# Second mixer of a two-block layer: gate rows between the near steps, taps and gate columns moved, three weight buffers in the recurrence, head states taken up later

### What does this kernel compute?

```python
def hybrid_mixer(hn, w_in, ...):
    proj = jnp.matmul(hn, w_in)
    a_qk, a_v, a_o, a_gates, b_q, b_k, b_v, b_r, b_lr = jnp.split(proj, idx, axis=-1)
    # half A: a gated recurrence (mLSTM), forward and backward, 4 heads
    qk = jax.nn.silu(dwconv3(a_qk, mlstm_conv_w, mlstm_conv_b))
    q_a, k_a, v_a = ...
    i_fw, f_fw, i_bw, f_bw = jnp.split(a_gates + mlstm_gate_b, 4, axis=-1)
    h_fw = mlstm_chunkwise(q_a, k_a, v_a, i_fw, log_sigmoid(f_fw))
    h_bw = flip(mlstm_chunkwise(flip(q_a), ..., flip(log_sigmoid(f_bw))))
    y_a = jax.nn.sigmoid(a_o) * head_rms_norm(h_fw + h_bw, mlstm_norm)
    # half B: gated linear attention, forward and backward, 4 heads
    o_fw = gla_chunkwise(q_b, k_b, v_b, la_fw)
    o_bw = flip(gla_chunkwise(flip(q_b), ..., flip(la_bw)))
    y_b = jax.nn.silu(b_r) * head_rms_norm(o_fw + o_bw, gla_norm)
    return jnp.matmul(jnp.concatenate([y_a, y_b], axis=-1), w_out)
```

### What was edited?

On VectorE the two functions for the gate rows become three parts, run after near steps 0, 1 and 2 of the first pair instead of after step 3; on ScalarE the copy of the stack row moves to follow near step 2, and the gate columns follow decay level 0 instead of 3. The convolution tiles are scaled before the levels and after levels 1 and 3 (3 and 5 before), and the taps move with them. WT gets a third buffer. A head's state sums are copied with one signal for each PSUM bank, its denominators, scaled states and sum come one to two steps later, and gate reading, root, SiLUs, transposes and gating of half B's output move by one or two steps. Two of the transposes go to other PSUM banks.

```diff
-        WT = put("WT", [P, 2, 2, T], F32, R + 36 * KB)
+        WT = put("WT", [P, 3, 2, T], F32, R + 32 * KB)
...
-        TBANK = (7, 7, 7, 7, 4, 5, 6, 7)
+        TBANK = (7, 0, 1, 7, 4, 5, 6, 7)
...
             def lstm_mix(n):
-                if j == 0 and h:
-                    pe.wait_ge(s_num, h)
                 for d in range(2):
                     pe.wait_ge(s_sw, 2 * n + d + 1)
                     tiles = range(j, NT) if d == 0 else range(0, j + 1)
+                    if j == 0 and h and d:
+                        pe.wait_ge(s_num, 3 * h)
                     for i in tiles:
                         m = NT * d + i
+                        if j == 0 and h and d == 0 and i in (0, 3):
+                            pe.wait_ge(s_num, 3 * h - 2 + i // 3)
...
             def turn_output(n):
-                    if n:
-                        pe.wait_ge(s_yg, n)
+                    if n == 1:
+                        pe.wait_ge(s_bcc, 2 * H2)
+                    if n == 3:
+                        pe.wait_ge(s_yg, 1)
...
             for n in range(NT * H2 + 1):
-                if n < 6:
+                if n < 3:
                     output_gate(n)
+                if 4 <= n < 7:
+                    output_gate(n - 1)
...
-                if 8 <= n < 12:
-                    turn_output(n - 8)
+                if 10 <= n < 14:
+                    turn_output(n - 10)
...
             for n in range(NT):
                 far_copied(n)
                 near_copied(n)
+                if n == 2:
+                    stack_row()
...
             heads_out(0)
-            stack_row()
             sums_copied(1)
+            conv_first_tap(0)
             keys_copied(1)
-            taps = {0: (0,), 1: (1,), 4: (2,), 6: (3,)}
+            taps = {0: (1,), 3: (2,), 5: (3,)}
             for l in range(NL):
                 decay_step(1, l)
                 for m in taps.get(l, ()):
                     conv_first_tap(m)
-                if l == 3:
+                if l == 0:
                     gate_columns()
...
                 if n and n % NT == 0:
                     for b, c in ((0, 3), (1, 3), (2, 2)):
-                        ins = A(NUM[:, 3 * b:3 * b + c, :].rearrange("p q c -> p (q c)"),
-                                PS[:, 4 + b, 0:c * (DV + 1)], ACT.Copy)
-                    ins.then_inc(s_num, 1)
-                if n % NT == 1 and n > 1:
+                        A(NUM[:, 3 * b:3 * b + c, :].rearrange("p q c -> p (q c)"),
+                          PS[:, 4 + b, 0:c * (DV + 1)], ACT.Copy).then_inc(s_num, 1)
+                if n % NT == 2 and n > NT:
                     scaled_states(n // NT - 1)
-                if n == 6:
+                if n == 7:
                     act.wait_ge(s_ybq, 1)
...
-                if 10 <= n < 14:
-                    high_gated(range(n - 10, n - 9))
+                if 12 <= n < 16:
+                    high_gated(range(n - 12, n - 11))
...
+            def gate_rows(part):
+                if part == 0:
+                    dve.wait_ge(s_rw8, 1)
...
+                if part == 1:
...
+                if part == 2:
...
             for n in range(NT):
                 near_summed(n)
-            gate_sums()
+                if n < NT - 1:
+                    gate_rows(n)
             gate_low(2)
             gate_low(3)
-            gate_maxima()
             conv_scaled(0)
+            conv_scaled(1)
             cumulated(2)
             cumulated(3)
-            conv_scaled(1)
...
-            scaled, tapped = {3: (2,), 5: (3,)}, {1: (0,), 2: (1,), 5: (2,), 7: (3,)}
+            scaled, tapped = {1: (2,), 3: (3,)}, {0: (1,), 4: (2,), 6: (3,)}
             distance(1, 0)
             distance(1, 1)
+            conv_tapped(0)
...
             def exponents(n):
-                if n >= 2:
-                    dve.wait_ge(s_mo, n - 1)
+                if n >= 3:
+                    dve.wait_ge(s_mo, n - 2)
...
             for n in range(NT * H2 + 1):
-                if n in (3, 6):
-                    gate_read(n // 3 + 1)
+                if n in (3, 7):
+                    gate_read(n // 4 + 2)
...
-                    if n % NT == 0:
+                    if n % NT == 1 and n > NT:
                         state_out(n // NT - 1)
-                    if n % NT == 1 and n > 1:
+                    if n % NT == 3 and n > NT:
                         state_sum(n // NT - 1)
...
-                if n == 7:
+                if n == 8:
                     dve.wait_ge(s_gn, 1)
                     V_.reciprocal(BSS, BSS).then_inc(s_bsr, 1)
-                if 9 <= n < 13:
-                    yb_gated(range(n - 9, n - 8))
+                if 11 <= n < 15:
+                    yb_gated(range(n - 11, n - 10))
+            state_out(H2 - 1)
             state_sum(H2 - 1)
```

More of the change, by code:

```diff
@@ L812, in lstm_mix @@
                     tiles = range(j, NT) if d == 0 else range(0, j + 1)
+                    if j == 0 and h and d:
+                        pe.wait_ge(s_num, 3 * h)
                     for i in tiles:
                         m = NT * d + i
+                        if j == 0 and h and d == 0 and i in (0, 3):
+                            pe.wait_ge(s_num, 3 * h - 2 + i // 3)
                         first = j == (0 if d == 0 else i) and m % 3 == 0
-                        ins = nc.tensor.matmul(state_bank(d, i), WT[:, n % 2, d, tokens(i)], VA[:, j, h, :],
+                        ins = nc.tensor.matmul(state_bank(d, i), WT[:, n % 3, d, tokens(i)], VA[:, j, h, :],
                                                start=first, stop=(j == NT - 1), skip_group_check=True)
@@ L838, in turn_output @@
                     pe.wait_ge(s_brr, H2)
-                    if n:
-                        pe.wait_ge(s_yg, n)
+                    if n == 1:
+                        pe.wait_ge(s_bcc, 2 * H2)
+                    if n == 3:
+                        pe.wait_ge(s_yg, 1)
                 else:
                     pe.wait_ge(s_ym, n - H2 + 1)
-                    pe.wait_ge(s_num, H2)
+                    pe.wait_ge(s_num, 3 * H2)
                     pe.wait_ge(s_yg, H2)
@@ L859, in _ @@
                     lstm_mix(n - 1)
-                if 8 <= n < 12:
-                    turn_output(n - 8)
+                if 10 <= n < 14:
+                    turn_output(n - 10)
             pe.wait_ge(s_sw, 2 * NT * H2)
             pe.wait_ge(s_bcc, 2 * H2)
+            pe.wait_ge(s_yg, H2)
             u0 = UNITS["wo2"][0]
@@ L1242, in _ @@
                         if off.stop > off.start:
-                            A(WT[:, n % 2, d, off], STAB[h % 2][:, d, off], ACT.Exp, bias=c)
-                        A(WT[:, n % 2, d, tokens(j)], WT[:, n % 2, d, tokens(j)], ACT.Exp).then_inc(s_w, 1)
+                            A(WT[:, n % 3, d, off], STAB[h % 2][:, d, off], ACT.Exp, bias=c)
+                        A(WT[:, n % 3, d, tokens(j)], WT[:, n % 3, d, tokens(j)], ACT.Exp).then_inc(s_w, 1)
                     if j == 2 and h < H2 - 1:
@@ L1531, in _ @@
             CF, CB, MF, MB = STK[rows, :], ROW[1], *MROWS
[L1533 to L1546, removed]
+            def gate_rows(part):
+                if part == 0:
+                    dve.wait_ge(s_rw8, 1)
+                    link(V_.scalar_tensor_tensor(LF, ROW[1], 0.0, ROW[2], ALU.min, ALU.subtract))
+                    V_.tensor_tensor_scan(B, LF, LF, 0.0, ALU.add, ALU.min)
+                if part == 1:
+                    link(V_.tensor_tensor_scan(BRV[:, ::-1], LF[:, ::-1], LF[:, ::-1], 0.0, ALU.add, ALU.min))
+                    V_.tensor_tensor(CF, IG, B, ALU.subtract)
+                    V_.tensor_tensor(CB, IG, BRV, ALU.subtract).then_inc(s_gabs, 1)
+                if part == 2:
+                    dve.wait_ge(s_gabs, 2)
+                    V_.tensor_tensor_scan(MF, CF, CF, 0.0, ALU.max, ALU.max)
+                    link(V_.tensor_tensor_scan(MB[:, ::-1], CB[:, ::-1], CB[:, ::-1], 0.0, ALU.max, ALU.max))
+                    V_.tensor_tensor(STK[64:72, :], B, MF, ALU.add)
+                    V_.tensor_tensor(STK[96:104, :], BRV, MB, ALU.add).then_inc(s_stkd, 1)
             def key_projected(name, n):
@@ L1697, in exponents @@
                     dve.wait_ge(s_bcc, 2 * h + 2)
-                if n >= 2:
-                    dve.wait_ge(s_mo, n - 1)
+                if n >= 3:
+                    dve.wait_ge(s_mo, n - 2)
                 for d in range(2):
                     c = CG[:, j, d, h + H2 * d:h + H2 * d + 1]
-                    V_.scalar_tensor_tensor(WT[:, n % 2, d, tokens(j)], STAB[h % 2][:, d, tokens(j)], c, NEG[:, d, :],
+                    V_.scalar_tensor_tensor(WT[:, n % 3, d, tokens(j)], STAB[h % 2][:, d, tokens(j)], c, NEG[:, d, :],
                                             ALU.add, ALU.add).then_inc(s_ad, 1)
@@ L1710, in weighted @@
                     c = slice(j * P, T) if d == 0 else slice(0, (j + 1) * P)
-                    w = WT[:, n % 2, d, c]
+                    w = WT[:, n % 3, d, c]
```

(2 more changed lines are left out.)

### Where does the old version spend its time?

The page is one execution under the profiler, slowest core; times in us unless marked ns, Lnnn a source line. Parts: engine busy times, 40 slices in busy tenths (PEclk is TensorE's granted clock), DMA queues, the critical chain, the costliest instruction groups (busy, mean ns, idle before and its releaser), DMA issues.

```text
span 1427.4 us, 15810 instructions
## 1 busy us (share of the span) xinstructions
PE 1327.6 (93%) x6260; PEld 1059.3 (74%) x6260; DVE 706.3 (49%) x913; ACT 367.3 (26%) x644; POOL 778.8 (55%) x475
## 2 busy tenths in 40 slices
PE   3999996999999999999999979988879999999994
PEld 2776775778888888887877857656768888888883
DVE  7562545575444442123867683555388744440004
ACT  3114333222111111012246352353322211120000
POOL 6453334386666656667665334030619866656662
PEclk7999998999999999999999989968989999999997
DMA  5221111223332323233332111100303323223321
GB/s 215 74 89 50 55 48 42 89 89 93 100 101 91 104 67 117 90 111 105 104 92 82 46 58 60 45 1 1 118 28 120 102 90 103 89 82 92 96 85 59
DMA packets 35417, 117.17 MB, mean 82 GB/s; under 512 B 3944, under 2 KB 4456, under 8 KB 35216
## 3 DMA queue, kind: packets, MB, share of 16 engines
q1 hardware_dynamic: 34848, 115.18, 25.6%
q10 hardware_dynamic: 496, 0.98, 0.2%
HBM read 114.05 MB, written 2.10 MB: 81 GB/s over the span
## 4 chain that ended last, share of the span: by engine, by line
PE 85%; DVE 10%; ACT 3%; issue 2%; DMA 0%; DVEq 0%; ACTq 0%
PE PS L397 26%; PE PS L398 25%; PE PS L399 25%; DVE ACC L1304 2%; PE PS L816 2%; PE PS L500 2%; PE PS L520 1%; PE PS L800 1%; PE PS L717 1%; DVE LVS L1604 1%; DVE GL L1294 1%; PE PS L511 1%; PE PS L450 1%; DVE SG L1511 1%; DVE TMP L1588 1%
## 5 line engine op out<-in xcount | busy, mean ns | idle before, releaser
L356 POOL TENSOR_SCALAR WH<-RAW 128x1024 fp32r<-128x1024 f32 (+1 forms) x227 | 241.0, 1062 | 546.2 <-DMA RAW<-in_w 545.9
L359 POOL TENSOR_TENSOR WL<-RAW,WH 128x1024 fp32r<-128x1024 f32 (+1 forms) x227 | 516.9, 2277 | 18.9
L397 PE MATMUL PS<-AH,WH 128*128 128x512 f32 x928 | 373.1, 402 | 35.1 <-DVE AL L1294 24.1
L398 PE MATMUL PS<-AL,WH 128*128 128x512 f32 x928 | 364.8, 393 | 0.0
L399 PE MATMUL PS<-AH,WL 128*128 128x512 f32 x928 | 364.6, 393 | 0.0
L397 PEld LDWEIGHTS PS<-AH,WH 128*128 128x128 f32 x928 | 176.0, 190 | 91.1 <-issue 35.8
L399 PEld LDWEIGHTS PS<-AH,WL 128*128 128x128 f32 x928 | 176.3, 190 | 37.8
L398 PEld LDWEIGHTS PS<-AL,WH 128*128 128x128 f32 x928 | 176.4, 190 | 36.6 <-issue 1.9
L398 PE MATMUL PS<-SL,WH 128*128 128x512 f32 x352 | 136.9, 389 | 0.0
L399 PE MATMUL PS<-SH,WL 128*128 128x512 f32 x352 | 136.9, 389 | 0.0
L397 PE MATMUL PS<-SH,WH 128*128 128x512 f32 x352 | 136.9, 389 | 0.0
(11 more groups left out here) (267 smaller groups left out, 1788.0 us busy)
## 6 DMA issues: line engine op xcount, KB each, us to landing
RAW<-in_w SPq DMA_DIRECT2D x163, 512.0 KB, 3.5
RAW<-in_w SPq DMA_DIRECT2D x32, 384.0 KB, 3.0
RAW<-in_w SPq DMA_DIRECT2D x32, 320.0 KB, 2.8
X<-in_x SPq DMA_DIRECT2D x4, 512.0 KB, 7.3
BT<-in_bias SPq DMA_DIRECT2D x1, 2048.0 KB, 13.8
out<-X SPq DMA_DIRECT2D x8, 256.0 KB, 2.2
PIN<-in_p ACTq DMA_DIRECT2D x1, 512.0 KB, 3.5
LM<-in_masks ACTq DMA_DIRECT2D x1, 224.0 KB, 2.7
```

Source lines behind the costliest of these rows:

```text
L356: nc.gpsimd.tensor_scalar(WH[:, slot, 0:width], RAW[:, slot, 0:width], 1.0, 1.0, ALU.mult, ALU.mult).then_inc(s_hi, 1)
L359: nc.gpsimd.tensor_tensor(WL[:, slot, 0:width], RAW[:, slot, 0:width], WH[:, slot, 0:width].bitcast(F32), ALU.subtract).then_inc(s_split, 1)
L397: nc.tensor.matmul(o, lh, rh, start=start, stop=False)
L398: nc.tensor.matmul(o, lh, rl, start=False, stop=False)
```

### How fast was the old version?

| what | value |
|---|---|
| time, median of 3 runs | 1430.85 us (1424.56 to 1431.78) |
| the profiled execution's own time | 1429.42 us |
| span of its profile | 1427.4 us |
| mean granted TensorE clock | 0.957 of full speed |
| busy: TensorE, VectorE, ScalarE, GpSimd | 1327.6, 706.3, 367.3, 778.8 us |
| chain that ended last: TensorE, VectorE, ScalarE | 85%, 10%, 3% |

### What was expected?

TensorE was taken to carry most of the chain that ended last, so only closing gaps in its second-mixer stream counts. Savings of 5.5 + 17.5 = 23 us gave 1408 us, range 1398 to 1419.

### What happened to the run time?

The edit saved 1.8% of the run time.

The changed kernel takes 1404.64 us (median of 5 runs, 1402.83 to 1411.67) against 1430.85 us (median of 5, 1424.56 to 1433.38) before. The ratio is 0.9822, with a 95% interval of 0.9800 to 0.9844: 26 us less, 1.8%. The profile after is of the run that took 1411.67 us, the longest of the five; its span is 1409.7 us.

The account below looks back on a forecast made before the run.

Parts of the forecast that it names:

- 5.5 us ahead of the recurrence: Second mixer, before the recurrence: earlier gate columns and convolution tile scaling let the value product start some 5.5 us earlier.
- 17.5 us in it: Recurrence: the ten steps up to the output product shrink from 59 to 41 us, saving about 17.5 us.
- the later sums: Recurrence: the head's sums come later, off the chain; mixes waited 11.7 us for weights behind them. No separate saving given.
- the third weight buffer: Recurrence: with three weight buffers VectorE no longer waits for the last mix but one. No separate saving given.
- Ten steps: Seventh score product to output product: 3.4 us per step plus some 7 us of other work, 41 us.
- an allowance of half a microsecond: Recurrence: saving put at about 17.5 us, allowing for the clock staying low in places.
- TensorE's wait for the gate columns: Ahead of the recurrence: the 5.0 us wait should vanish with the columns written after decay level 0.
- its wait for the fourth convolution tile: Ahead of the recurrence: the 5.2 us wait moves rather than vanishes, as TensorE arrives earlier and three taps remain.
- The gate rows: Between near steps: they fill VectorE's idle time but alone bring nothing, held by TensorE's key and query units.
- The feared case: Recurrence: NUM copies held until later head sums finish stall every head and keep the clock low; 1440 us, slower 0.02.

### Why was the prediction right, and where it was not?

The forecast was 1408 us (1398 to 1419), the sum of 5.5 us ahead of the recurrence and 17.5 us in it. Measured were 1404.64 us, against 1430.85 before, and in the trace 6.3 and 18.8 us.

**The main cause.** Most of the gain, the 18.8 us in the recurrence, comes from taking a finished head's sums up later: its denominators and sum on VectorE and its scaled states on ScalarE. With these three put back where they stood, and all else of the change kept, the recurrence took 84.7 us instead of 68.7 and the kernel 1419.57 us instead of 1404.64; three profiles of the full change's recurrence code gave 68.7, 69.1 and 73.5 us. VectorE works through its instructions in order. With the sums early it stood up to 7.3 us behind ScalarE's copy of a finished head's sums (up to 4.1 us in the kernel before), then ran the sum, while TensorE waited for the next steps' weights: TensorE's idle time in the recurrence is 14.8 us before, 18.5 us with the sums put back, 5.5 us after. With the sums put back, 11.5 us of its waits for weights end behind a sum and 6.9 behind denominators. The longest, 7.58 us, stands behind a sum that took 8.5 us with its squares instead of 1.8, while GpSimd worked.

**Half of the gain is clock, and part of that is luck.** Of the 18.8 us, 9.2 are gaps closed; 9.6 come from the granted clock, 0.77 of full speed in the recurrence before and 0.92 after. In the trace after the change the clock falls from 2.4 to 1.2 GHz behind a short wait: a score product takes 1.12 us ahead of it and 2.07 us behind a mix that waited 1.39 us, and the mean granted clock of the 10.2 us from that mix on is 0.56. The Trainium skill, TensorE: Matmul & The Clock Gate, in the section HAM oscillation — how this bites in real kernels, describes a kernel in which each wait lets the clock fall, so that the work behind it starts slowly every time. The trace agrees that the clock falls at waits, with 0.59 in a 20 us stretch with two of them before and 0.88 in the same stretch after; but not each time, as a wait of 1.39 us at the same step, in a run that took back only the changes ahead of the recurrence, left it at 1.00 over 10 us. Nor does the clock follow the idle time from one profile of this recurrence code to the next: 8.7 us idle at 0.95, 5.5 at 0.92, 5.3 at 0.84.

**The step that was wrong.** For the recurrence the prediction named two things, the later sums and, first, the third weight buffer, with which VectorE would no longer wait for the last mix but one. That wait is real, 18.6 us of VectorE's time in the recurrence before, but it was not what held TensorE.

```profile
DVE WT L1702 <- PE PS L816: 18.6, 8, 3.7
DVE COL L1718 <- ACT NUM L1253: 10.0, 3, 4.1
```

The second row, VectorE's wait for the copied sums, is the shorter one and stands where the gain was. With two buffers and all else changed the recurrence took 71.9 us and the kernel 1409.63 us, with a ratio to the kernel before of 0.9853 (0.9826 to 0.9881) against 0.9822 (0.9800 to 0.9844) for the whole change. The buffer's 3.2 us lie within the spread of the same code, and the runs do not show that it is worth anything. The longest wait in a list need not be the one that counts.

**The size in the recurrence.** Ten steps, from the seventh score product to the output product, were put at 41 us and took 41.5 (59.0 before). The estimate took VectorE's and ScalarE's work per step, and VectorE is nearly full in part of that stretch after the change, 19.4 of 20 us between 940 and 960; over the ten steps it is busy 34.7 of 41.5 us and TensorE 36.2. That the size fits to half a microsecond is luck in part: the same code took 41.9 and 46.3 us for these steps in two other profiles, with VectorE busy 34.7 and 34.4 us. TensorE's clock there was 0.87, 0.93 and 0.75, and for the clock the sum had no term beyond an allowance of half a microsecond.

**Ahead of the recurrence.** The forecast was that TensorE's wait for the gate columns would vanish and its wait for the fourth convolution tile only move, and that the value product would start some 5.5 us earlier. The traces show the waits so: 5.0 us for the gate columns became none, 5.2 us for the tile became 5.8, and the value product starts 6.3 us earlier after the turned stack. The size has two parts: the waits give 4.5 us, and 1.8 us come from products that ran at half speed behind the first wait (0.63 us each instead of 0.39) and no longer do, which the forecast did not have. The early columns need the early tile: with early columns but the tile scaled as late as before, TensorE waited 10.7 us for that tile and the stretch shrank by 1.4 us instead of 6.3. The early tile alone was not tried. One detail was off: two taps, not the three that were named, stand ahead of that tile's scaling on VectorE.

**The gate rows.** Their move was said to bring nothing, since TensorE's key and query units hold what follows. The stage from the first near step to the turned stack took 40.7 us before and 41.6 after, and 41.6 in a run with the gate rows in their old place; with them in the new place another run shows 40.7.

**The feared case**, copies of the sums held back until late sums are done and 1440 us, did not come: TensorE waits for no copy, and its mixes wait 5.1 us in all for weights, in two waits. The larger, 3.67 us, stands before the very last mix, behind the third head's sum.

**What stays open.** How the 16 us of the early sums divide between the wait for the copy, the sum and its collision with GpSimd. With only the denominators put back early the recurrence took 76.6 us and the kernel 1416.54 us; but TensorE's idle time did not grow, only its clock fell, and the clock alone moved the same recurrence code between 68.7 and 73.5 us in two profiles. What sets the clock within one code was not tried; the 73.5 us come from another chip than the 69.1. The changes ahead of the recurrence are worth 6.3 us in the trace, but with them alone taken back the kernel took 1416.95 us, 12 us more; no trace shows where the difference lies.

### What carries over to other kernels?

On an engine that runs its instructions in order, work that nobody waits for soon must not stand, with its own wait in front, ahead of work that the bottleneck needs next; moving it one or two steps back was worth 16 us here, while for another buffer no gain beyond the spread was shown. When two waits follow each other on one engine, look which producer is last after the first is gone: curing one alone moved the wait, 5.2 to 10.7 us, and left 1.4 us. Compare stretches between the same instructions, not only whole times, when a part is worth a few us: the runs of one kernel here spread by 9 to 13 us.

### What did the runs show of the hardware that was not expected?

A wait of TensorE can cost more than its length, and not always the same: a mix that waited 1.39 us was followed by a score product of 2.07 us in the changed kernel, and by one of 1.12 us at the same step in a run that took back only the changes ahead of the recurrence. Two profiles with the same recurrence code differ by 4.8 us (68.7 and 73.5), with TensorE idle for 5.5 and 5.3 us, so by the clock alone, 0.92 and 0.84.

Some VectorE instructions take several times as long while GpSimd works. VectorE and then GpSimd in the changed kernel, same times:

```profile
929.28 1.13 DVE L1739 SCALAR_TENSOR_TENSOR YM<-NUM,COL,TMP 128x128 f32<-128x128 f32 x4
...
942.65 0.88 DVE L1722 SCALAR_TENSOR_TENSOR WT<-PS,WT 128x384 f32<-128x384 f32 x2
...
958.70 3.16 DVE L1739 SCALAR_TENSOR_TENSOR YM<-NUM,COL,TMP 128x128 f32<-128x128 f32 x4
```

```profile
942.67 2.35 POOL L359 TENSOR_TENSOR WL<-RAW,WH 128x1024 fp32r<-128x1024 f32 x1
...
958.74 2.71 POOL L380 TENSOR_TENSOR YL<-BR,YH 128x512 fp32r<-128x512 f32 x2 [1.55 <-ACT YH L1215]
```

The head sum's four instructions take 1.13 us alone and 3.16 us while GpSimd subtracts (5.72 us with the sums put back early, where GpSimd worked throughout); the weights, one operand of which lies in PSUM, take 0.88 us under GpSimd as they do without. The Trainium skill, SBUF — State Buffer, section Who interferes with whom, says that a VectorE instruction with two SBUF inputs contends with a GpSimd one that reads SBUF, and one with at most one SBUF input, outside the two-port modes, does not; these rows agree. Here the stretch of 2.0 us (3.16 minus 1.13) lies ahead of the last weights, for which TensorE waits 3.67 us. Fewer such collisions are not the cause of the gain: from 915 us to the end of the recurrence they lengthen VectorE's instructions by some 4.4 us before the change and 8.0 us after (each stretched one minus the same instruction alone). What counts is where one falls: with the sums put back early, 6.7 us of them stood ahead of weights for which TensorE waited 7.58 us.
